# HGRN2 heads: the fifth weight slab in another slot, and the low-part subtraction on GpSimd instead of VectorE

## The chip, the core and the metric

The kernel runs on one core of one Trainium2 chip. The metric is the device time of one execution in microseconds (us). Engines are called TensorE (PE, its weight loads PEld), VectorE (DVE), ScalarE (ACT), GpSimd (POOL) and SyncE (SP, which only issues DMAs here).

## The reference, cut to what matters

One step of a diffusion backbone on 128 context tokens and 512 latent tokens, together T = 640 columns, with the same weights: a feed-forward part, a mixer, a second feed-forward part. In the mixer an HGRN2 recurrence with 8 heads stands beside a retention with 4 heads; both read projections of the same input h.

```
x = x + 0.5 * g1 * swiglu(modulate(rms_norm(x)))            # w13, w2
proj = h @ w_in                                             # all heads' inputs, 5 x 128 columns for a HGRN2 head
q, f_f, f_b, iv, gate = silu / sigmoid of a head's five parts
S_t = diag(f_t) S_(t-1) + k_t v_t^T ;  o_t = S_t^T q_t      # forwards and backwards
o_hg = head_rms(o_f + o_b) * hg_norm_w * silu(hog)
x = x + g2 * ((sigmoid(gr) * y_ret + sigmoid(gh) * y_hg) @ w_o)
x = x + 0.5 * g3 * swiglu(modulate(rms_norm(x)))
```

## The kernel before

Weights come from DRAM as 240 slabs of 128 x 1024 fp32, in the order in which they are used. SyncE loads slab n into one of three slots of `raw`. Each slab is then split in two: the high part `w_hi` is a copy in the engine's shorter format (fp32r), the low part `w_lo` is `raw - w_hi`. TensorE multiplies a slab (`project`, `products`, L335) in 8 steps over k, 6 matmuls of 320 columns each: `w_hi * h_hi`, `w_hi * h_lo`, `w_lo * h_hi`. `raw`, `w_hi` and `w_lo` share the slot number, which `PHASES` gives for each slab of a step; two accumulators (`acc`) alternate.

The class `Stream` numbers the slabs and works out the waits. `gap[name, p]` is the smallest distance, over all steps, from slab p of a phase back to the slab before it in the same slot. A load waits until slab n - gap is split (`slot_clear` against `split_done`), a split waits until TensorE is done with slab n - gap (`slot_clear` against `slab_done`). A phase's first step counts too, so the phase ahead of it can make the gap smaller. With the slots of before the gaps of the five slabs of a head are 2, 2, 4, 3, 3; slab 1 and slab 4 are both in slot 1.

Outside the HGRN2 heads GpSimd does both halves of the split (`split_slab`, L311 and L313). In the HGRN2 phase GpSimd splits the five slabs of head 0 and slab 0 of head 1 and then stands still; from then on ScalarE makes the high part (`split_hi_act`, L320) and VectorE the low part (`split_lo_dve`, L325), at fixed places of their programs, up to slab 5 of the first retention head. Then GpSimd goes on.

Body m of the heads (`hg_body_pe`, `hg_act`, `hg_dve`, eight of them) interleaves the five slab products of head m+1 with the attention work of head m. On TensorE, in order: slab 0; the transposes of v (`hg_vt_pe`, L914); k-steps 0 and 1 of slab 1; unit 0; and then units 1 to 7 with 2 to 4 k-steps between them; the transposes of k (`hg_kt_pe`), the outer products (`hg_kv_pe`), the outputs (`hg_out_pe`), and the row sums (`hg_ss_pe`, L965). A unit is ten small products that need VectorE's operands of one level (`hg_arguments` L787 to L797, then exponentials on ScalarE L730 and L731, then `hg_operands` L805) and whose result VectorE merges (`hg_score_read`, L825 and L831).

At the end of a body ScalarE copies k (L750), makes one `w_hi` (L320), runs the next head's six sigmoids, loads another table, four logarithms (`hg_start_act`), squares the outputs (L758), empties the accumulator of slab 4 (L694), and normalises. TensorE's row sums wait for those squares, and slab 0 of the next head stands behind them. VectorE meanwhile runs `hg_start_dve`, `hg_ogated` (L902), and `hg_sums_dve`: ten scans (L855), the new head's k (L859, L860) and level 0's arguments; then it writes `o_hg` (L908), which counts `hg_out`. At the start of a body ScalarE makes one `w_hi`, waits for `hg_out`, issues a DMA (`s_in`) and copies the transposed v out of `mix[0]` (L727, `hg_v`); unit 0 writes into the same `mix[0]` and so waits for that copy. VectorE at the same place makes the `w_lo` of slab 1 first (L325).

Of the kernel before, what the change touches and what calls it, by code (L numbers as in the profile page):

```python
# [28 lines left out]
F32 = mybir.dt.float32  # L29
# [7 lines left out]
KT = D_MODEL // P  # L37
# [23 lines left out]
CREDIT = 4  # L61


PHASES = []
for _f in (1, 2):
    if _f == 2:
        PHASES += [("hg", HG_HEADS, (0, 1, 2, 0, 1), (0, 1, 0, 1, 0)),
                   ("ret", RET_HEADS, (0, 1, 2, 0, 1, 2), (0, 1, 0, 1, 0, 1)),
                   ("gate", KT, (0, 1, 2, 1), (0, 1, 0, 1)),
                   ("wo", KT // 4, (0, 2, 1, 2), (0, 1, 0, 1))]  # L70
    for _c, _n in enumerate(FF_CHUNKS):
        PHASES += [(f"up{_f}{_c}", _n // 2, (0, 1, 2, 1), (0, 1, 0, 1)),
                   (f"down{_f}{_c}", KT // 4, (0, 1, 2, 1), (0, 1, 0, 1))]

# [98 lines left out]
def build(nc, d):  # L173

    ctx = ExitStack()
    with ctx:
# [144 lines left out]

        def split_lo_dve(dve, name, p, i):
            slot = ST.phase[name][1][p]
            dve.wait_ge(hi_done, ST.index(name, p, i) + 1)
            dve.tensor_tensor(w_lo[:, slot, :], raw[:, slot, :], w_hi[:, slot, :].bitcast(F32),  # L325
                              ALU.subtract).then_inc(split_done, 1)
# [394 lines left out]
        def hg_act(act, m, h, next_evac, slabs):  # L721
# [6 lines left out]
            for u in range(LEVELS):  # L728
                act.wait_ge(hg_arg, N_ARG * m + u + 1)
                act.activation(k_lev[:, u % 3, :], k_lev[:, u % 3, :], ACT.Exp)  # L730
                act.activation(e_q[:, u % 2, :], e_q[:, u % 2, :], ACT.Exp).then_inc(hg_exp, 1)  # L731
                if u in (1, 3, 5):
                    next_evac((1, 3, 5).index(u))
                if u in (0, 2, 4):
                    split_hi_act(act, *slabs[1 + (0, 2, 4).index(u)])

# [11 lines left out]
            for n in range(2):  # L748
                act.wait_ge(hg_ktok, 2 * m + n + 1)
                act.activation(k_tok[:, n].rearrange("p c t -> p (c t)"), mix_r[n][:, 0:4 * P],  # L750
                               ACT.Copy).then_inc(mixed[n], 1)
            split_hi_act(act, *slabs[4])
            if h is not None:
# [53 lines left out]
        def split_hg(pool):  # L807

            for p in range(5):
                split_slab(pool, "hg", p, 0)  # L810
            split_slab(pool, "hg", 0, 1)

        def hg_slabs(h):

            return [("hg", p, h) for p in range(1, 5)] + [("hg", 0, h + 1)]

        RET_SLABS = [("ret", p, 0) for p in range(1, 6)]

# [45 lines left out]

        def hg_dve(dve, m, h, slabs):
            split_lo_dve(dve, *slabs[0])
            for u in range(LEVELS):
                hg_arguments(dve, m, u + 1)
                hg_operands(dve, m, u)
                hg_score_read(dve, m, u)  # L870
                if u in (1, 3, 5):
                    split_lo_dve(dve, *slabs[1 + (1, 3, 5).index(u)])
            hg_arguments(dve, m, LEVELS + 1)
            hg_score_read(dve, m, LEVELS)
            hg_operands(dve, m, LEVELS)
            hg_operands(dve, m, LEVELS + 1)
            split_lo_dve(dve, *slabs[4])

# [423 lines left out]
        def _(pool):  # L1302
# [5 lines left out]
            for name, steps, slots, _ in PHASES:  # L1308
                if name == "hg":
                    split_hg(pool)  # L1310
                    pool.wait_ge(hi_done, ST.index("ret", 0, 1))
                    pool.wait_ge(split_done, ST.index("ret", 0, 1) + CREDIT)
                elif name in LAST.values():
# [85 lines left out]
        def _(act):  # L1399
# [19 lines left out]
            hg_start_act(act, 0)  # L1419
            act.wait_ge(hi_done, ST.index("hg", 1, 1))  # L1420
            with act.Fori(1, HG_HEADS) as h:
# [31 lines left out]
        def _(dve):  # L1453
# [31 lines left out]
            hg_sums_dve(dve, 0)  # L1485
            dve.wait_ge(split_done, ST.index("hg", 1, 1) + CREDIT)
            with dve.Fori(1, HG_HEADS) as h:
                hg_dve(dve, h - 1, h, hg_slabs(h))
            hg_dve(dve, HG_HEADS - 1, None, RET_SLABS)
            ret_tables_dve(dve)  # L1490
# [101 lines left out]
```

## Time and profile before

| | |
|---|---|
| time, median of 3 runs | 2042.55 us (2042.14 to 2042.76) |
| the profiled execution: time / span | 2041.4 us / 2039.5 us |
| mean granted TensorE clock | 0.976 |
| busy: PE, DVE, ACT, POOL | 94%, 49%, 25%, 40% |
| HGRN2 bodies (about 606 to 1040 us) | eight, 54.3 us each in the middle |
| chain that ended last | PE 82%, DVE 10%, issue 3%, ACT 2% |

A row of a timeline gives start, duration, engine, line, operation, the tile written and those read, and in brackets how long the engine stood idle before and what ended that. Durations of neighbouring instructions of one engine overlap by about 0.1 us, so a step is best read from one start to the next.

### The profile page before, as it was taken

To read this page: it belongs to the slowest core of one execution; us is meant where nothing else is said; L and a number is where in the kernel's file an instruction comes from. 1 tells how busy PE (TensorE), PEld (TensorE's weight loads), DVE (VectorE), ACT (ScalarE), POOL (GpSimd) and SP (SyncE) were. 2 spreads that over 40 slices of the span, in tenths; PEclk is the share of its full clock that TensorE was granted. 3 is DMA by queue.
4 is the path that set the end of the run, shared out by engine and by line. 5 is a ranking of instruction groups with operands and counts; after the bars stand their busy time and mean duration, and the time that the engine had idled before them with its cause. 6 is when DMAs were issued, how large, how long until landed. Compare 5 with 4: busy or idle time off the path is not lost.

```text
span 2039.5 us, 33687 instructions
## 1 busy us (share of the span) xinstructions
PE 1923.0 (94%) x13036; PEld 1898.0 (93%) x13036; DVE 1006.1 (49%) x1458; ACT 511.3 (25%) x727; POOL 807.7 (40%) x436
## 2 busy tenths in 40 slices
PE   5898999999789999999999998999998999999997
PEld 4898999999689999999989998999997999999996
DVE  8776577476537888888851324210134221221123
ACT  2311001001146655566642213200114010100011
POOL 5355555566720000000032233445555555455455
PEclk8999999999899999999999999999998999999999
DMA  7343243334211111111121121112221122221222
GB/s 264 153 157 112 104 165 133 136 114 148 90 54 55 57 54 46 57 57 37 56 90 62 57 62 52 61 63 82 70 75 62 62 83 76 69 82 64 81 83 83
DMA packets 52484, 176.71 MB, mean 87 GB/s; under 512 B 6848, under 2 KB 9664, under 8 KB 52032
## 3 DMA queue, kind: packets, MB, share of 16 engines
q1 hardware_dynamic: 47952, 170.11, 23.8%
q10 hardware_dynamic: 4464, 5.64, 0.8%
q8 instruction: 49, 0.80, 0.2%
q14 instruction: 19, 0.16, 0.0%
HBM read 171.00 MB, written 4.72 MB: 86 GB/s over the span
## 4 chain that ended last, share of the span: by engine, by line
PE 82%; DVE 10%; issue 3%; ACT 2%; DMA 1%; DVEq 0%; SPq 0%; ACTq 0%
PE acc L335 74%; PE mix L927 4%; DVE ada_prod L425 2%; PE mix L1216 1%; PE mix L946 1%; DVE hg_bf L855 1%; DMA ada_raw<-ada_dram 1%; DVE hg_pb L855 1%; DVE hg_lo L1109 1%; PE mix L1200 1%; ACT L713 1%; PE mix L1211 0%; DVE w_lo L325 0%; PE mix L1224 0%; DVE hg_srun L892 0%
## 5 line engine op out<-in xcount | busy, mean ns | idle before, releaser
L311 POOL TENSOR_SCALAR w_hi<-raw 128x1024 fp32r<-128x1024 f32 x200 | 243.8, 1219 | 1178.7 <-PE acc L335 1085.2
L335 PE MATMUL acc<-h_hi,w_hi 128*128 128x320 f32 x2816 | 660.0, 316 | 52.1 <-DVE h_lo L529 31.5
L335 PE MATMUL acc<-h_hi,w_lo 128*128 128x320 f32 x2816 | 644.4, 310 | 0.0
L335 PE MATMUL acc<-h_lo,w_hi 128*128 128x320 f32 x2816 | 644.2, 310 | 0.0
L335 PEld LDWEIGHTS acc<-h_hi,w_hi 128*128 128x128 f32 x2816 | 470.9, 189 | 59.7 <-issue 52.8
L313 POOL TENSOR_TENSOR w_lo<-raw,w_hi 128x1024 fp32r<-128x1024 f32 x200 | 512.6, 2563 | 16.6
L335 PEld LDWEIGHTS acc<-h_lo,w_hi 128*128 128x128 f32 x2816 | 473.7, 189 | 0.0
L335 PEld LDWEIGHTS acc<-h_hi,w_lo 128*128 128x128 f32 x2816 | 473.1, 189 | 0.0
L425 DVE CUSTOM_DVE_ANT_0 ada_prod<-ada_raw,c_row 128x1024 f32<-128x1024 f32 x130 | 229.9, 1804 | 4.2 <-DMA ada_raw<-ada_dram 1.4
L540 DVE SCALAR_TENSOR_TENSOR x<-acc,mod,x 128x128 f32 x168 | 63.2, 432 | 239.5 <-PE acc L335 238.9
L335 PE MATMUL acc<-u_hi,w_hi 128*128 128x320 f32 x704 | 163.6, 314 | 13.1 <-DVE x L540 13.0
L568 DVE TENSOR_TENSOR u_full<-gate_a,acc 128x640 f32<-128x640 f32 x44 | 36.1, 821 | 264.1 <-PE acc L335 264.0
L335 PE MATMUL acc<-u_lo,w_hi 128*128 128x320 f32 x704 | 162.6, 312 | 0.0
L335 PE MATMUL acc<-u_hi,w_lo 128*128 128x320 f32 x704 | 162.3, 312 | 0.0
L554 ACT ACTIVATE gate_a<-acc 128x640 f32<-128x640 f32 x44 | 31.0, 706 | 438.2 <-PE acc L335 438.2
L335 PEld LDWEIGHTS acc<-u_hi,w_hi 128*128 128x128 f32 x704 | 120.0, 192 | 14.3 <-issue 13.7
L570 DVE TENSOR_TENSOR u_lo<-u_full,u_hi 128x640 f32 x44 | 104.8, 2382 | 45.6 <-ACT u_hi L556 45.6
L335 PEld LDWEIGHTS acc<-u_lo,w_hi 128*128 128x128 f32 x704 | 120.2, 192 | 0.0
L335 PEld LDWEIGHTS acc<-u_hi,w_lo 128*128 128x128 f32 x704 | 119.9, 191 | 0.0
L556 ACT ACTIVATE u_hi<-u_full 128x640 f32 x44 | 32.5, 739 | 317.8 <-DVE u_full L568 317.8
L1235 DVE TENSOR_TENSOR sig_buf<-sig_buf,acc 128x640 f32<-128x640 f32 x16 | 13.1, 820 | 157.6 <-PE acc L335 157.6
L927 PE MATMUL mix<-hg_qlev,hg_klev 128*128 128x128 f32 x560 | 71.5, 275 | 0.0
(214 smaller groups left out, 1910.0 us busy)
## 6 DMA issues: line engine op xcount, KB each, us to landing
raw<-w_dram SPq DMA_DIRECT2D x240, 512.0 KB, 3.7
ada_raw<-ada_dram SPq DMA_DIRECT2D x65, 512.0 KB, 5.4
ada_pe<-ada_pe_dram SPq DMA_DIRECT2D x7, 512.0 KB, 9.7
x<-x_dram SPq DMA_DIRECT2D x2, 1280.0 KB, 10.2
y_dram<-x SPq DMA_DIRECT2D x8, 320.0 KB, 2.4
c_row<-in_c_dram SPq DMA_DIRECT2D x1, 1024.0 KB, 5.1
hg_sin<-s_hg_dram ACTq DMA_DIRECT2D x8, 128.0 KB, 2.0
out_hg_dram<-hg_sfin ACTq DMA_DIRECT2D x8, 128.0 KB, 1.7
```

Source lines behind the costliest of these rows:

```text
L311: pool.tensor_scalar(w_hi[:, slot, :], raw[:, slot, :], 1.0, 1.0, ALU.mult, ALU.mult).then_inc(hi_done, 1)
L313: pool.tensor_tensor(w_lo[:, slot, :], raw[:, slot, :], w_hi[:, slot, :].bitcast(F32), ALU.subtract).then_inc(split_done, 1)
L335: last = pe.matmul(acc[g][:, b, 0:HT], w[:, s, k * P:(k + 1) * P], tile[:, b * HT:(b + 1) * HT], start=(k == 0 and n == 0), stop=(k == k_t ...
L425: last = dve.tensor_tensor_reduce(out=ada_prod[:, e, :], in0=ada_raw[:, s, :], in1=c_row[:, e, :], scale=1.0, scalar=0.0, op0=ALU.mult, op ...
L540: last = dve.scalar_tensor_tensor(out=x[:, tile, lo:hi], in0=src, scalar=mod[:, part, tile, e:e + 1], in1=x[:, tile, lo:hi], op0=ALU.mult, ...
L554: act.activation(halves(gate_a[:]), acc_v[0], ACT.Silu).then_inc(evacuated[0], 1)
L556: act.activation(u_hi[:, j, :], u_full[:], ACT.Copy).then_inc(uhi_done, 1)
L568: dve.tensor_tensor(halves(u_full[:]), halves(gate_a[:]), acc_v[1], ALU.mult).then_inc(evacuated[1], 1)
L570: dve.tensor_tensor(u_lo[:, j, :], u_full[:], u_hi[:, j, :].bitcast(F32), ALU.subtract).then_inc(ulo_done, 1)
L713: act.preload_act_table_set("natural_log_exp_and_others")
L855: last = dve.tensor_tensor_scan(out, ones[:], g[:, c * P:(c + 1) * P], 0.0, ALU.mult, ALU.add)
L927: last = pe.matmul(mix_r[g][:, cols], ks[:, cols], qs[:, cols], start=True, stop=True)
```

## The change

- The fifth slab of an HGRN2 head (p = 4) goes into slot 2 instead of slot 1. The `down` phases use slots (0, 2, 1, 2) instead of (0, 1, 2, 1).
- In the HGRN2 bodies GpSimd makes the low part (`split_lo_pool`); VectorE no longer does. GpSimd's loop over the heads stands where it had only waited.
- The range that ScalarE and the second engine split starts one slab later: slab 1 of head 1 is split by GpSimd alone, and each body splits slabs 2, 3, 4 of its next head and slabs 0 and 1 of the one after it. For the first retention head it is slabs 2 to 5 (slabs 0 and 1 come in the body before).
- ScalarE's high parts stand at other places: slab 2 at the start of the body, slab 3 after level 1, slab 4 after level 5, slabs 0 and 1 one after the other at the end (before: one at the start, after levels 0, 2 and 4, and one at the end).

```diff
--- before.py
+++ after.py
@@ -64,13 +64,13 @@
 PHASES = []
 for _f in (1, 2):
     if _f == 2:
-        PHASES += [("hg", HG_HEADS, (0, 1, 2, 0, 1), (0, 1, 0, 1, 0)),
+        PHASES += [("hg", HG_HEADS, (0, 1, 2, 0, 2), (0, 1, 0, 1, 0)),
                    ("ret", RET_HEADS, (0, 1, 2, 0, 1, 2), (0, 1, 0, 1, 0, 1)),
                    ("gate", KT, (0, 1, 2, 1), (0, 1, 0, 1)),
                    ("wo", KT // 4, (0, 2, 1, 2), (0, 1, 0, 1))]
     for _c, _n in enumerate(FF_CHUNKS):
         PHASES += [(f"up{_f}{_c}", _n // 2, (0, 1, 2, 1), (0, 1, 0, 1)),
-                   (f"down{_f}{_c}", KT // 4, (0, 1, 2, 1), (0, 1, 0, 1))]
+                   (f"down{_f}{_c}", KT // 4, (0, 2, 1, 2), (0, 1, 0, 1))]
 
 
 class Stream:
@@ -319,10 +319,10 @@
             act.wait_ge(slab_done, ST.slot_clear(name, p, i))
             act.activation(w_hi[:, slot, :], raw[:, slot, :], ACT.Copy).then_inc(hi_done, 1)
 
-        def split_lo_dve(dve, name, p, i):
+        def split_lo_pool(pool, name, p, i):
             slot = ST.phase[name][1][p]
-            dve.wait_ge(hi_done, ST.index(name, p, i) + 1)
-            dve.tensor_tensor(w_lo[:, slot, :], raw[:, slot, :], w_hi[:, slot, :].bitcast(F32),
+            pool.wait_ge(hi_done, ST.index(name, p, i) + 1)
+            pool.tensor_tensor(w_lo[:, slot, :], raw[:, slot, :], w_hi[:, slot, :].bitcast(F32),
                               ALU.subtract).then_inc(split_done, 1)
 
         def products(pe, name, p, k, src_hi, src_lo, k_tiles=KT):
@@ -731,8 +731,8 @@
                 act.activation(e_q[:, u % 2, :], e_q[:, u % 2, :], ACT.Exp).then_inc(hg_exp, 1)
                 if u in (1, 3, 5):
                     next_evac((1, 3, 5).index(u))
-                if u in (0, 2, 4):
-                    split_hi_act(act, *slabs[1 + (0, 2, 4).index(u)])
+                if u in (1, 5):
+                    split_hi_act(act, *slabs[1 + (1, 5).index(u)])
 
             u = LEVELS
             act.wait_ge(hg_arg, N_ARG * m + u + 1)
@@ -749,7 +749,8 @@
                 act.wait_ge(hg_ktok, 2 * m + n + 1)
                 act.activation(k_tok[:, n].rearrange("p c t -> p (c t)"), mix_r[n][:, 0:4 * P],
                                ACT.Copy).then_inc(mixed[n], 1)
-            split_hi_act(act, *slabs[4])
+            for slab in slabs[3:]:
+                split_hi_act(act, *slab)
             if h is not None:
                 hg_start_act(act, h)
             act.wait_ge(hg_fin, m + 1)
@@ -808,13 +809,14 @@
 
             for p in range(5):
                 split_slab(pool, "hg", p, 0)
-            split_slab(pool, "hg", 0, 1)
+            for p in range(2):
+                split_slab(pool, "hg", p, 1)
 
         def hg_slabs(h):
 
-            return [("hg", p, h) for p in range(1, 5)] + [("hg", 0, h + 1)]
-
-        RET_SLABS = [("ret", p, 0) for p in range(1, 6)]
+            return [("hg", p, h) for p in range(2, 5)] + [("hg", p, h + 1) for p in range(2)]
+
+        RET_SLABS = [("ret", p, 0) for p in range(2, 6)]
 
         def hg_score_read(dve, m, u):
 
@@ -862,19 +864,15 @@
             dve.wait_ge(hg_query, h + 1)
             hg_arguments(dve, h, 0)
 
-        def hg_dve(dve, m, h, slabs):
-            split_lo_dve(dve, *slabs[0])
+        def hg_dve(dve, m, h):
             for u in range(LEVELS):
                 hg_arguments(dve, m, u + 1)
                 hg_operands(dve, m, u)
                 hg_score_read(dve, m, u)
-                if u in (1, 3, 5):
-                    split_lo_dve(dve, *slabs[1 + (1, 3, 5).index(u)])
             hg_arguments(dve, m, LEVELS + 1)
             hg_score_read(dve, m, LEVELS)
             hg_operands(dve, m, LEVELS)
             hg_operands(dve, m, LEVELS + 1)
-            split_lo_dve(dve, *slabs[4])
 
             dve.wait_ge(hg_dec, m + 1)
             dve.wait_ge(hg_sin_ld, 16 * (m + 1))
@@ -1308,8 +1306,11 @@
             for name, steps, slots, _ in PHASES:
                 if name == "hg":
                     split_hg(pool)
-                    pool.wait_ge(hi_done, ST.index("ret", 0, 1))
-                    pool.wait_ge(split_done, ST.index("ret", 0, 1) + CREDIT)
+                    with pool.Fori(1, HG_HEADS) as h:
+                        for slab in hg_slabs(h):
+                            split_lo_pool(pool, *slab)
+                    for slab in RET_SLABS:
+                        split_lo_pool(pool, *slab)
                 elif name in LAST.values():
                     n = {v: k for k, v in LAST.items()}[name]
                     for p in range(4):
@@ -1417,7 +1418,7 @@
             for p in range(5):
                 hg_evac(act, 0, p)
             hg_start_act(act, 0)
-            act.wait_ge(hi_done, ST.index("hg", 1, 1))
+            act.wait_ge(hi_done, ST.index("hg", 2, 1))
             with act.Fori(1, HG_HEADS) as h:
                 hg_act(act, h - 1, h, lambda p: hg_evac(act, h, p), hg_slabs(h))
             hg_act(act, HG_HEADS - 1, None, lambda p: ret_evac(act, 0, p), RET_SLABS)
@@ -1483,10 +1484,9 @@
             dve.wait_ge(masks_in, 16)
             hg_start_dve(dve, 0)
             hg_sums_dve(dve, 0)
-            dve.wait_ge(split_done, ST.index("hg", 1, 1) + CREDIT)
             with dve.Fori(1, HG_HEADS) as h:
-                hg_dve(dve, h - 1, h, hg_slabs(h))
-            hg_dve(dve, HG_HEADS - 1, None, RET_SLABS)
+                hg_dve(dve, h - 1, h)
+            hg_dve(dve, HG_HEADS - 1, None)
             ret_tables_dve(dve)
             with dve.Fori(1, RET_HEADS) as h:
                 ret_dve(dve, h - 1, False)
```

## Rows read from the trace of the kernel before

**Rows 1.** One 50 us stretch of the heads: engines' busy us, TensorE clock, DMA share

```profile
750.00:800.00 50.00, 47.54 (x349) 46.71 (x348) 40.07 (x75) 31.66 (x46) 0.00 (x0) 1.00 0.17 58
```

**Rows 2.** What TensorE's queue waited for, 600 to 1060 us: total, times, longest

```profile
PE acc L335 <- DVE w_lo L325: 19.4, 8, 7.3
```

**Rows 3.** ScalarE timeline, one head (start us, us, ..., [idle before <- releaser])

```profile
758.00 1.06 ACT L320 ACTIVATE w_hi<-raw 128x1024 fp32r<-128x1024 f32 x1
...
771.86 1.04 ACT L320 ACTIVATE w_hi<-raw 128x1024 fp32r<-128x1024 f32 x1
...
779.07 0.70 ACT L727 ACTIVATE hg_v<-mix 128x640 f32<-128x640 f32 x1 [6.17 <-DVE o_hg L908]
...
780.92 1.05 ACT L320 ACTIVATE w_hi<-raw 128x1024 fp32r<-128x1024 f32 x1
...
781.87 0.73 ACT L730 ACTIVATE hg_klev<-hg_klev 128x640 f32<-128x640 f32 x1
```

**Rows 4.** VectorE timeline, same head

```profile
772.49 1.66 DVE L855 TENSOR_TENSOR_SCAN hg_pb<-ones,hg_gb 128x128 f32<-128x128 f32 x5
774.27 0.83 DVE L859 TENSOR_TENSOR hg_kf<-hg_bf,hg_kf 128x640 f32<-128x640 f32 x1
...
777.58 0.82 DVE L908 TENSOR_TENSOR o_hg<-hg_ogated,hg_orstd 128x640 f32 x1
778.32 1.22 DVE L325 TENSOR_TENSOR w_lo<-raw,w_hi 128x1024 fp32r<-128x1024 f32 x1
```

**Rows 5.** TensorE timeline, same head: row sums, slab 1, unit 0

```profile
769.00 1.34 PE L965 MATMUL mix<-hg_osquare,ones 128*128 128x320 f32 x4 [0.72 <-ACT hg_osquare L758]
...
779.67 0.55 PE L335 MATMUL acc<-h_hi,w_hi 128*128 128x320 f32 x2 [1.74 <-DVE w_lo L325]
...
781.52 1.28 PE L927 MATMUL mix<-hg_q,hg_ksum 128*128 128x128 f32 x10
```

**Rows 6.** Level 2's operand on VectorE, and unit 3 that reads it on TensorE

```profile
790.35 0.81 DVE L805 TENSOR_TENSOR hg_qlev<-hg_q,hg_eq 128x640 f32<-128x640 f32 x1
...
792.81 1.28 PE L927 MATMUL mix<-hg_qlev,hg_klev 128*128 128x128 f32 x10
```

**Rows 7.** One line's instructions, whole span: duration min/median/max ns, first and last start

```profile
L313 POOL TENSOR_TENSOR w_lo<-raw,w_hi x200: 2343/2416/3478, 40.5 to 2013.0; 128x1024 fp32r<-128x1024 f32 x100
...
L425 DVE CUSTOM_DVE_ANT_0 ada_prod<-ada_raw,c_row x130: 1210/1225/3428, 10.8 to 526.8; 128x1024 f32<-128x1024 f32 x130
```

**Rows 8.** GpSimd and VectorE side by side in an up phase, timeline

```profile
313.39 3.26 POOL L313 TENSOR_TENSOR w_lo<-raw,w_hi 128x1024 fp32r<-128x1024 f32 x1
...
314.31 3.42 DVE L425 CUSTOM_DVE_ANT_0 ada_prod<-ada_raw,c_row 128x1024 f32<-128x1024 f32 x1
```

**Rows 9.** Two windows about a gap of TensorE: granted clock stands behind POOL

```profile
502.00:504.00 2.00, 0.00 (x0) 0.00 (x0) 1.82 (x4) 0.00 (x0) 1.86 (x1) 0.98 0.00 0
504.00:506.00 2.00, 0.85 (x3) 0.88 (x4) 2.00 (x6) 0.74 (x1) 1.96 (x1) 0.50 0.00 0
```

**Rows 10.** First head body, TensorE and VectorE timelines

```profile
613.85 0.89 PE L335 MATMUL acc<-h_hi,w_hi 128*128 128x320 f32 x2 [7.30 <-DVE w_lo L325]
...
622.27 1.28 PE L927 MATMUL mix<-hg_qlev,hg_klev 128*128 128x128 f32 x10
...
615.24 0.82 DVE L805 TENSOR_TENSOR hg_qlev<-hg_q,hg_eq 128x640 f32<-128x640 f32 x1
```

**Rows 11.** Retention's first head: GpSimd, VectorE and TensorE timelines

```profile
1048.15 1.05 POOL L311 TENSOR_SCALAR w_hi<-raw 128x1024 fp32r<-128x1024 f32 x1 [4.57 <-PE acc L335]
...
1052.80 2.41 POOL L313 TENSOR_TENSOR w_lo<-raw,w_hi 128x1024 fp32r<-128x1024 f32 x1
...
1053.58 1.78 DVE L1036 TENSOR_TENSOR ret_tmp<-ret_tmp 128x128 f32<-128x128 f32 x1 [8.94 <-ACT ret_tmp L1031]
...
1067.43 2.75 DVE L1120 TENSOR_TENSOR ret_rot<-ret_rot,ret_tmp 128x640 f32<-128x640 f32 x1
...
1070.31 2.32 PE L1185 MATMUL mix<-ret_rot 128*128 128x128 f32 x10 [5.05 <-DVE ret_rot L1120]
```

## Prediction

> **What bounds the kernel now.** The change lies in the HGRN2 heads, so I read that stretch first: the windows, then what TensorE's queue waited for, then the timelines of one head. In the windows TensorE is busy 47.54 of 50 us, VectorE 40.07, ScalarE 31.66, and GpSimd does nothing [rows 1]. TensorE is the bound, with small holes. The table of its waits names one large cause: VectorE's low part of a slab, 19.4 us in eight waits, 7.3 in the first body [rows 2], so 12.1 / 7 = 1.7 us in each of the other seven.
>
> The timeline of a head shows why. Slab 1 uses the slot of the last head's slab 4. ScalarE makes its high part at 771.86 [rows 3], but VectorE reaches the low part only behind the scans, the new k, level 0's arguments and o_hg, at 778.32 [rows 4]; slab 1's product starts at 779.67 after 1.74 us of standing, unit 0 at 781.52 [rows 5]. From unit 0 to the outer products TensorE runs densely: level 2's operand, for example, ends at 790.35 + 0.81 = 791.16, and the unit that reads it starts at 792.81, 1.65 us later [rows 6]. So a head's period is that dense part plus a chain from its end to the next unit 0. The chain runs over ScalarE (k copies, a high part at 758.00, table, sigmoids, table, logarithms, squares; the row sums wait 0.72 us for the squares [rows 3, 5]), then over VectorE to o_hg.
>
> **A second wait lies close behind.** Unit 0 also needs v copied out of the PSUM tile it writes. ScalarE does that after `hg_out`: it stood 6.17 us for o_hg, started at 779.07 and took 0.70 [rows 3]. o_hg ended at 777.58 + 0.82 = 778.40 [rows 4]. So v is free 779.77 - 778.40 = 1.4 us after o_hg, whoever makes the low part.
>
> **The change, part by part, for one head of the seven.**
>
> 1. *Slab 4 in slot 2, GpSimd for the low part.* Slab 1 is now ready in the body before. The gaps become 2, 3, 3, 3, 2; the `down` part of the change is what makes slab 1's gap 3 and not 2, since the phase's first step counts. The wait for the low part goes. If nothing else moved, slab 1 could start at 779.67 - 1.74 = 777.93, and its two k-steps end 1.85 us later at 779.8, just when v is free: unit 0 at 779.8, a gain of 1.7 us. That is the most it can bring.
>
> 2. *A second high part at the end of the body.* ScalarE does two in a row where it did one. From the start of one to the next instruction is 781.87 - 780.92 = 0.95 us [rows 3]. It stands on the chain: table, sigmoids, logarithms, squares, row sums, slab 0 and `hg_ogated` all come 0.95 later. The one taken away in the levels lay where ScalarE had idle time and gives nothing back.
>
> 3. *GpSimd beside VectorE.* In the up phases both work at once, and the trace shows what that does. GpSimd's low part takes 2416 ns in the median, at most 3478; a product of VectorE takes 1225 ns in the median, at most 3428 [rows 7]. One pair: GpSimd's starts at 313.39 and lasts 3.26, so it is held until about 314.3; VectorE's next instruction starts at 314.31, with no idle time ahead of it, and takes 3.42 instead of 1.23 [rows 8]. So GpSimd gets in between two back-to-back instructions of VectorE, and the second is held until GpSimd is done: 2.2 us lost. The low part of slab 2 now falls into the chain: ScalarE's high part moves from 771.86 to 772.8 and ends at 773.9, and VectorE is then in the second five scans, which move from 772.49 [rows 4] to 773.4 to 775.1. GpSimd comes in at a scan's end, at about 774.1, and holds VectorE for 2.3 us (between 2.19 of the pair and 2.42, GpSimd's median). No row has a scan beside GpSimd. Lower bound: the scans pass, and only the new k, from 774.27 + 0.95 = 775.2 on, is held until 773.9 + 2.4 = 776.3: 1.1 us. Below that, no hold at all: 0. I take 2.3, since the row nearest to it is a VectorE instruction with two SBUF inputs, which a scan (ones, g) is too.
>
> The low parts of slabs 0 and 1 run from about 759.1 to 763.9 and hold the first steps of `hg_start_dve` by about 1 us; ScalarE needs their results only behind six sigmoids and a table load, so this is hidden. Those of slabs 3 and 4 fall into levels 2 and 6; 2.3 us against the 1.65 us of slack [rows 6] would not be covered alone, but VectorE is freed of its own low parts there, three of 1.22 us [rows 4]. I cost them at nothing; without that cover it is up to 1 us each.
>
> So o_hg ends at 778.40 + 0.95 + 2.3 = 781.65, v is free at 783.05, unit 0 starts at 783.1 instead of 781.52: **+1.6 us per head, 7 x 1.6 = +11.2 us.** The lock eats the gain, and the bound is now the v copy, not the weights.
>
> (The Trainium skill, page "SBUF — State Buffer", section "Who interferes with whom", says that a VectorE instruction with two SBUF inputs contends with a GpSimd instruction that reads SBUF and that the later one blocks in full. The trace agrees for element-wise products, with the 3.42 us above. By that rule the scans are held as well and the sum is the one given; without it the 1.1 us bound would stand, 0.35 us per head instead of 1.6.)
>
> 4. *TensorE's clock.* TensorE would be done with slab 1's two k-steps at 777.93 + 0.95 + 1.85 = 780.7 and stand until 783.1, 2.4 us. In one gap of an up phase it does nothing in the whole window 502 to 504, and the granted clock is 0.98 there and 0.50 in the next window: it fell about 2 us into the gap, from the 2.4 to the 1.2 GHz level [rows 9]. With gaps of 1.74 us the clock stays at 1.00 [rows 1, 5]. At 2.4 us I expect a fall in about half of the seven. Price: the ten products of L1185 behind a gap of 5.05 us take 2.32 us [rows 11], ten of the same size at the upper level 1.28 [rows 5], so 1.0 more for these alone, and the low stretch need not end with them. I take 1.7 for a fall: **3.5 x 1.7 = +6 us** (0 to +12).
>
> 5. *First body.* GpSimd alone splits slab 1 of head 1, well before its use; the 7.30 us wait [rows 10] goes. TensorE then stands before unit 1 instead. Its operand was ready at 615.24 + 0.82 = 616.06 [rows 10]; minus VectorE's low part (1.2), plus the hold (2.3): 617.2 instead of a unit at 622.27, 5.0 us earlier, less about 1.5 for a clock fall in a gap of some 4 us: **-3.5 us** (-6 to -2).
>
> 6. *Retention, first head.* Slab 1's gap there becomes 3 instead of 2, so GpSimd need not wait the 4.57 us before its high part at 1048.15. The pair that ran to 1052.80 + 2.41 = 1055.2 comes 3.5 us earlier and misses L1036 at 1053.58, which it held by 1.5 us. That instruction heads a chain (tables, rotation) on which TensorE waits 5.05 us at 1070.31; with 1.5 us less, the rotation at 1067.43 (2.75 us, held by a low part) meets the 1.05 us high part instead, 1.1 more. Some 2.6 us, and in half of the cases no clock fall: **-3.5 us** (-5 to 0).
>
> The other phases: a gap of 3 instead of 4 for the third slab of `down` and of the `up` behind it changes nothing, because the second slab, which the same queue handles first, waits for a later product already (gap 2). Loads wait in the same order.
>
> **Sum.** 2041.4 + 11.2 + 6.0 - 3.5 - 3.5 = 2051.6 for the profiled execution. The median of the runs lies 1.15 above it: **2052.7 us, +0.5%.**
>
> **The rivals.**
> - *Hold without clock falls* (term 4 is 0): 2046.7. The gap of 2.4 us lies between the two lengths seen, so this is a real case. Chance 0.2, half of it within 0.2%.
> - *The scans are not held* (term 3 is 1.1 us). Unit 0 comes 0.35 later per head, +2.5, the first body gains about 5, no falls: 2042.55 + 2.5 - 5 - 3.5 = 2036.5. For it: no row with a scan beside GpSimd. Against: both inputs are in SBUF. Chance 0.15.
> - *No cost of sharing where it counts; the faster side.* GpSimd is itself kept out until the chain is over, or starts too late to matter. Only the 0.95 us of ScalarE stays: unit 0 at 780.8, 0.7 earlier per head, -5; first body -6; retention -3.5: 2028. It decides when GpSimd's low part starts after about 779. Against it: GpSimd was let in after one instruction in rows 8. Chance 0.08.
> - *More than forecast:* falls in all seven gaps, or VectorE also late in levels 2 and 6: +6 to +10, about 2061. Chance 0.12.
> - *The change does not do what it says* (slab 1 waits for slab 4 still): excluded as far as the gaps go, since they come out as 3; its time would be above 2055 and is in the case before.
>
> **How the numbers follow.** The forecast case (hold, some falls) has 0.45. A difference of 0.2% (4.1 us) is about what a measurement of this kernel can tell from no change. Slower: 0.45 x 0.95 + 0.1 + 0.12, about 0.63; faster: 0.08 + 0.11, about 0.19; the rest 0.18. The range leaves out the case at 2028 and the end of the one at 2061: 2036 to 2061.
>
> **What would show each step right or wrong.** In the profile after: no wait of TensorE for `w_lo` in the heads; instead a wait of unit 0 (L927) for `hg_v` (L727), about 2.4 us, seven times, and 1.7 us in front of the row sums. VectorE's scans or the new k (L855, L859) with a longest of 2.5 to 3 us; GpSimd's low parts of 2.4 us or slightly more in the heads; periods of the heads of 55.9 to 57.6 us instead of 54.3. If the periods are below 54.3, step 3 is wrong: either the scans are not held, or GpSimd came in elsewhere. If TensorE waits inside the levels (on L805), my cover for slabs 3 and 4 failed. If the clock stays at 1.00 in all heads, step 4 is wrong.

## The result, and the profile of the changed kernel

| | before | changed |
|---|---|---|
| median of the runs | 2042.35 us (2041.32 to 2042.76, 4 runs) | 2057.07 us (2055.72 to 2059.38, 4 runs) |
| ratio to before | | 1.0075, 95% interval 1.006 to 1.009 |
| the profiled execution: span | 2039.5 us | 2054.1 us |
| mean granted TensorE clock | 0.976 | 0.974 |

The change makes the kernel 14.7 us slower. In the page of the changed kernel, the line of the engines' busy time and the new group of GpSimd's low parts in the heads (its count, busy us, mean ns, idle time ahead):

```profile
PE 1927.0 (94%) x13036; PEld 1902.1 (93%) x13036; DVE 1017.1 (50%) x1418; ACT 509.1 (25%) x726; POOL 907.3 (44%) x477
...
L325 POOL TENSOR_TENSOR w_lo<-raw,w_hi 128x1024 fp32r<-128x1024 f32 x39 | 95.4, 2454 | 353.9 <-ACT w_hi L320 353.9
```

GpSimd makes 39 low parts at 2454 ns where VectorE made them at 1.2 us [rows 4]; nobody waits for them. What TensorE's queue waits for between 600 and 1080 us, the two rows that recur in the heads (total, times, longest):

```profile
PE mix L925 <- ACT hg_v L727: 17.2, 8, 2.3
PE mix L963 <- ACT hg_osquare L759: 11.7, 7, 1.7
```

The wait for the low part [rows 2] is gone. In its place unit 0 waits for the v copy, and the wait in front of the row sums, 0.72 us before [rows 5], is now 1.7 us. One head, engine by engine. Its clock times lie close to those of the head shown of before: the high part at the end of the body starts at 758.27 us where it started at 758.00 [rows 3], and unit 0 then comes at 783.20 instead of 781.52. ScalarE (answers rows 3):

```profile
758.27 2.00 ACT L320 ACTIVATE w_hi<-raw 128x1024 fp32r<-128x1024 f32 x2
...
773.08 1.04 ACT L320 ACTIVATE w_hi<-raw 128x1024 fp32r<-128x1024 f32 x1
...
782.45 0.70 ACT L727 ACTIVATE hg_v<-mix 128x640 f32<-128x640 f32 x1 [8.32 <-DVE o_hg L906]
```

The high parts of slabs 0 and 1 stand together at 758.27 (x2, 2.00 us). v is copied at 782.45, after 8.32 us of waiting for o_hg. VectorE (answers rows 4 and 6):

```profile
763.23 1.28 DVE L839 TENSOR_SCALAR hg_gf<-hg_gf,lb_rest 128x640 f32<-128x640 f32 x1
...
773.71 3.82 DVE L857 TENSOR_TENSOR_SCAN hg_pb<-ones,hg_gb 128x128 f32<-128x128 f32 x5
...
780.96 0.82 DVE L906 TENSOR_TENSOR o_hg<-hg_ogated,hg_orstd 128x640 f32 x1
...
787.51 3.02 DVE L806 TENSOR_TENSOR hg_qlev<-hg_q,hg_eq 128x640 f32<-128x640 f32 x1
```

The second five scans take 3.82 us where they took 1.66. The first `hg_gf` (1.28 instead of 0.55) and level 1's operand (3.02 instead of 0.82) are held too. GpSimd, which stood still here before:

```profile
759.41 4.76 POOL L325 TENSOR_TENSOR w_lo<-raw,w_hi 128x1024 fp32r<-128x1024 f32 x2 [9.68 <-ACT w_hi L320]
774.20 2.42 POOL L325 TENSOR_TENSOR w_lo<-raw,w_hi 128x1024 fp32r<-128x1024 f32 x1 [10.04 <-ACT w_hi L320]
787.27 2.58 POOL L325 TENSOR_TENSOR w_lo<-raw,w_hi 128x1024 fp32r<-128x1024 f32 x1 [10.65 <-ACT w_hi L320]
```

Its low part at 774.20 lies in the middle of the scans that begin at 773.71, the one at 787.27 in front of the operand at 787.51. TensorE (answers rows 5):

```profile
770.22 1.34 PE L963 MATMUL mix<-hg_osquare,ones 128*128 128x320 f32 x4 [1.68 <-ACT hg_osquare L759]
...
783.20 1.38 PE L925 MATMUL mix<-hg_q,hg_ksum 128*128 128x128 f32 x10 [2.30 <-ACT hg_v L727]
...
787.07 1.28 PE L925 MATMUL mix<-hg_qlev,hg_klev 128*128 128x128 f32 x10
```

So unit 0 stands 2.30 us. One line's scans over the whole run, min/median/max ns:

```profile
L857 DVE TENSOR_TENSOR_SCAN hg_pb<-ones,hg_gb x40: 393/398/2575, 605.7 to 1003.6; 128x128 f32<-128x128 f32 x40
```

In each of the seven heads one scan of 398 ns becomes some 2575: it is held 2.2 us.

The head period, from unit 0 to unit 0, was 54.33 us (54.25 to 54.35) in the six bodies behind the first. Now it is 55.84 us in three of them (the last 55.69), and 57.38 in the other three. What sets these three apart is TensorE's clock, the column behind the five busy shares (here PE, PEld, DVE, ACT, POOL and then the clock), in the windows about unit 0 at 725.83:

```profile
722.00:726.00 4.00, 1.71 (x12) 1.44 (x11) 4.00 (x9) 0.92 (x2) 0.00 (x0) 1.00 0.11 33
726.00:728.00 2.00, 2.00 (x14) 2.00 (x15) 0.96 (x3) 2.00 (x4) 0.00 (x0) 0.77 0.08 26
728.00:730.00 2.00, 2.00 (x10) 2.00 (x9) 2.00 (x5) 1.82 (x3) 0.11 (x1) 0.50 0.00 0
730.00:732.00 2.00, 2.00 (x15) 2.00 (x15) 2.00 (x2) 1.37 (x2) 2.00 (x1) 0.88 0.00 0
```

The engine stands for 2.3 us of the first window, and from about 727.1 for 3.4 us it runs at the lower level (0.50, 1.2 GHz). Such a stretch behind a gap is called a fall below. There are four in the heads, at 727.1, 839.7, 897.7 and 1010.4 us.

The sum over the span, in differences of starts of the same product in both traces:

| stretch | change, us |
|---|---|
| up to slab 0 of head 1 (596.75 instead of 598.68) | -1.9 |
| first body, up to the next unit 0, without the head term below | -2.4 |
| heads: 7 x 1.51 | +10.6 |
| four clock falls in the heads x 1.53 | +6.1 |
| last body and the start of the retention, up to the product of ret_rot | +0.1 |
| from there to the last outputs of the retention | +1.2 |
| from there to the end | +0.9 |
| together | +14.6 |

Of the change only the slots of `down` touch the first stretch, and they are not what moves it. Kernels with the old slots reach slab 0 of head 1 at 597.4 to 598.7 us, kernels with the new ones at 596.3 to 600.3, and the latest are those with the longest low stretches of the clock in the feed-forward part (54.6 us before the heads in e6_high_before_k and e9_ret_after_out, 47.8 in the changed kernel). The last two stretches were not taken apart, except that behind ret_rot the low stretch is 6.8 us long instead of 3.4.

### The profile page after: what moved, and what is told of

It reads as the page before. It is cut to its first block, busy times and chain, and to the rows that moved or that the text cites. A ratio compares the mean times of both kernels' runs of the same rounds, so it can differ in the third digit from the quotient of the medians.

```text
span 2054.1 us, 33703 instructions
## 1 busy us (share of the span) xinstructions
PE 1927.0 (94%) x13036; PEld 1902.1 (93%) x13036; DVE 1017.1 (50%) x1418; ACT 509.1 (25%) x726; POOL 907.3 (44%) x477
## 3 DMA queue, kind: packets, MB, share of 16 engines
q10 hardware_dynamic: 4464, 5.64, 0.9%
## 4 chain that ended last, share of the span: by engine, by line
PE 79%; DVE 10%; ACT 4%; issue 4%; DMA 1%; ACTq 0%; DVEq 0%; SPq 0%
PE acc L335 72%; PE mix L925 4%; DVE ada_prod L425 2%; DVE hg_pb L857 1%; PE mix L1214 1%; DMA ada_raw<-ada_dram 1%; DVE hg_bf L857 1%; DVE hg_lo L1107 1%; PE mix L1198 1%; ACT L713 0%; ACT L698 0%; PE mix L1209 0%; PE mix L1222 0%; ACT w_hi L320 0%; DVE mod L404 0%
## 5 line engine op out<-in xcount | busy, mean ns | idle before, releaser
L313 POOL TENSOR_TENSOR w_lo<-raw,w_hi 128x1024 fp32r<-128x1024 f32 x201 | 518.2, 2578 | 16.8
L325 POOL TENSOR_TENSOR w_lo<-raw,w_hi 128x1024 fp32r<-128x1024 f32 x39 | 95.4, 2454 | 353.9 <-ACT w_hi L320 353.9
```

Source lines behind the costliest of these rows:

```text
L313: pool.tensor_tensor(w_lo[:, slot, :], raw[:, slot, :], w_hi[:, slot, :].bitcast(F32), ALU.subtract).then_inc(split_done, 1)
L325: pool.tensor_tensor(w_lo[:, slot, :], raw[:, slot, :], w_hi[:, slot, :].bitcast(F32), ALU.subtract).then_inc(split_done, 1)
```

## Experiments

Each kernel is a small edit of the changed kernel or of the kernel before, run beside the kernel before on the same chip. Times are medians; "period" is unit 0 to unit 0 in most of the middle heads, without falls. Periods and falls come from one traced execution of each kernel.

| run | us | ratio to before, 95% | period | falls in the heads |
|---|---|---|---|---|
| before | 2042.4 to 2044.0 | 1 | 54.33 | 0 |
| changed | 2057.07 | 1.0075 (1.006 to 1.009) | 55.84 | 4 |
| e1_low_after_out | 2035.3 | 0.9962 (0.9951 to 0.9974) | 53.68 | 0 |
| e2_low_on_vector | 2034.49 | 0.9953 (0.9937 to 0.9969) | 53.68 | 0 |
| e3_pool_old_slots | 2047.8 | 1.0026 (1.0017 to 1.0036) | 54.91 | 2 |
| e4_fill_gap | 2047.8 | 1.0029 (1.0018 to 1.0041) | 55.84 | 0 |
| e5_v_copy_free | 2032.75 | 0.9953 (0.9936 to 0.9969) | 53.27 | 0 |
| e6_high_before_k | 2048.73 | 1.0030 (1.0019 to 1.0041) | 55.12 | 2 |
| e7_second_copy | 2048.08 | 1.0029 (1.0017 to 1.0040) | 55.28 | 0 |
| e8_three | 2026.61 | 0.9928 (0.9912 to 0.9945) | 52.55 | 0 |
| e9_ret_after_out | 2051.71 | 1.0043 (1.0026 to 1.0059) | 55.84 | 5 |
| e10_four | 2023.75 | 0.9902 (0.9885 to 0.9918) | 52.57 to 52.82 | 0 |
| e11_without_low_wait | 2021.61 | 0.9888 (0.9872 to 0.9905) | 52.57 | 0 |

### Is it the hold of the scans?

e1_low_after_out lets GpSimd begin slab 2's low part only when o_hg is done:

```diff
                     with pool.Fori(1, HG_HEADS) as h:
+                        pool.wait_ge(hg_out, h)
                         for slab in hg_slabs(h):
                             split_lo_pool(pool, *slab)
+                    pool.wait_ge(hg_out, HG_HEADS)
                     for slab in RET_SLABS:
```

> The changed kernel, but GpSimd waits for the last head's o_hg (hg_out) before it makes the low part of slab 2, so that this low part no longer meets the ten scans. Theory (the hold of the scans on the chain is the larger cost): no scan above 0.45 us, unit 0 starts 2.2 us earlier in each of seven heads (-15), TensorE's wait for the v copy shrinks from 2.3 to about 0.1 us and with it the four clock falls of the heads go (-6): about 2036 us, head period 54.3 - 0.7 = 53.6. Rival (ScalarE's second high part at the end of the body is the cost, the hold is covered): 2055 to 2058.

Measured: 2035.3 us, the period 53.68 as expected. Two of TensorE's waits and the scans' row of this kernel:

```profile
PE mix L963 <- ACT hg_osquare L759: 11.7, 7, 1.7
PE mix L925 <- ACT hg_v L727: 1.2, 1, 1.2
L857 DVE TENSOR_TENSOR_SCAN hg_pb<-ones,hg_gb x40: 394/400/404, 606.2 to 985.1; 128x128 f32<-128x128 f32 x40
```

The longest scan is 404 ns. The v copy is waited for only in the first body; in the six heads behind it TensorE stands 0.13 us, and in the last not at all. No clock falls in the heads. One wait on an engine that is not the bound takes 22 us off. That is the hold (7 x 2.16 us) and the falls behind it (6.1 us); the rival, which expected no change, is out.

e2_low_on_vector keeps slots and ScalarE's places of the change and gives the low parts back to VectorE:

```diff
+        def hg_dve(dve, m, h, slabs):
+            split_lo_dve(dve, *slabs[0])
             for u in range(LEVELS):
...
+                if u in (2, 6):
+                    split_lo_dve(dve, *slabs[1 + (2, 6).index(u)])
...
+            for slab in slabs[3:]:
+                split_lo_dve(dve, *slab)
```

> Only the slots and ScalarE's new places of the change: the low parts in the heads stay on VectorE (slab 2 at the start of the body, slab 3 after level 2, slab 4 after level 6, slabs 0 and 1 at the end). Theory: no hold at all, only the 0.95 us of ScalarE: unit 0 some 0.7 us earlier per head than in the kernel before (-5), the first body's 7.3 us wait mostly gone (-4 to -5): 2032 to 2034 us. Rival (the new slots or ScalarE's order cost the time, GpSimd is harmless): 2050 or more.

Measured: 2034.49 us, period 53.68 in five heads. The slots and the order of the change make the kernel 8 us faster than before; the engine swap on top of them costs 22 to 23.

e3_pool_old_slots does the other half alone: `split_lo_pool` in the kernel before, with the loop on GpSimd, and the old slots and places.

```diff
                     split_hg(pool)
+                    with pool.Fori(1, HG_HEADS) as h:
+                        for slab in hg_slabs(h):
+                            split_lo_pool(pool, *slab)
+                    for slab in RET_SLABS:
+                        split_lo_pool(pool, *slab)
```

> The kernel before with its old slots and ScalarE's old places, but GpSimd makes the low parts in the heads. Theory: slab 1 is ready 2.4 us after its high part, at about 775.5 on the scale of the head shown, so TensorE does not wait for it; the scans are held by 2.2 us and unit 0 waits for v, +0.5 us per head against before (+4), one clock fall in about three of seven gaps of 2.2 us (+4), the first body some 4 us shorter: 2044 to 2049 us. Rival (the engine swap alone explains the whole loss): 2055 to 2058.

Measured: 2047.8 us. The period is 54.91 us, 0.58 above before, with two falls. Its waits:

```profile
PE mix L923 <- ACT hg_v L727: 16.0, 7, 2.3
PE mix L961 <- ACT hg_osquare L758: 5.2, 7, 0.7
PE acc L335 <- POOL w_lo L325: 5.0, 1, 5.0
```

The same 2.3 us in front of unit 0 come up, with the old slots and without ScalarE's second high part. The wait for the low part is left only in the first body. So GpSimd does free slab 1 in time, even in the slot that the change gave up; what it takes away on VectorE is more.

### Is unit 0 bound by the v copy?

e5_v_copy_free takes away one wait of ScalarE at the start of a body. The copy needs the outputs of the last head to be done with the old v and s_in, and ScalarE has waited for those (`hg_o`) already:

```diff
-            act.wait_ge(hg_out, m + 1)
             act.dma_start(s_in[:], d["s_hg"][m]).then_inc(hg_sin_ld, 16)
```

> The changed kernel, but ScalarE does not wait for hg_out before it loads s_in and copies v (it has waited for the same head's outputs, hg_o, before). Theory (unit 0 is bound by the v copy, which is bound by o_hg): unit 0 starts as soon as slab 1's two k-steps are done, no wait for hg_v; TensorE then waits some 0.7 us in front of unit 1 for the operand of level 0, because the scans are still held. Unit 1 comes 1.9 us earlier per head (-13) and the falls of the heads go (-6 to -9): 2035 to 2038 us. Rival (the v copy only stands in for something else that ends at the same time): 2055 or more.

Measured: 2032.75 us, 2 us below the lower end expected.

```profile
PE mix L924 <- ACT hg_v L726: 1.2, 1, 1.2
L856 DVE TENSOR_TENSOR_SCAN hg_pb<-ones,hg_gb x40: 393/399/2575, 606.5 to 984.4; 128x128 f32<-128x128 f32 x40
```

The scans are held as long as ever (2575 ns), and yet the period is 53.27, 1.06 below that of before. So here a held scan costs nothing in itself: it costs through o_hg and the v copy behind it. I had expected a wait of 0.7 us in front of unit 1, and there is none in the heads. VectorE ends that operand at 778.36 on this kernel's scale and TensorE reads it at 778.74.

### What does the clock cost?

e4_fill_gap puts twelve unused products in front of unit 0:

```diff
             next_head(1, range(0, 2))
+            mix_free(pe, 1, Uses.hg[1] + HG1 * m)
+            for n in range(12):
+                b = n % 2
+                pe.matmul(mix[1][:, b, 0:HT], w_hi[:, 1, 0:P], h_hi[:, 0, b * HT:(b + 1) * HT], start=True, stop=True)
             hg_unit_pe(pe, m, 0)
```

> The changed kernel with twelve extra products of 320 columns on TensorE in the gap in front of unit 0 (into the free tile mix[1], never read): 1.75 us of work, in a gap of 2.3. Theory (clock falls in the heads cost about 1.5 us each, four of them, and one in the first body): unit 0 starts as late as before after o_hg, the clock stays at 1.00 in the heads, 2057 - 6 to 8 = 2049 to 2051 us, and the runs lie closer together than 3.7 us. Rival (falls cost nothing or do not depend on this gap): 2057 or a little above.

Measured: 2047.8 us, 9 us less for more work and 1.2 us below the lower end expected. The same 400 us of this kernel and of the changed one, the clock behind the five busy shares:

```profile
650.00:1050.00 400.00, 384.67 (x2800) 378.37 (x2799) 312.17 (x530) 231.31 (x334) 89.46 (x38) 1.00 0.16 52
```

```profile
650.00:1050.00 400.00, 372.34 (x2682) 366.37 (x2681) 313.42 (x533) 228.79 (x332) 83.69 (x35) 0.98 0.15 52
```

1.00 against 0.98, and all periods are 55.84: unit 0 comes no earlier, only the falls are gone. They account for 4 x 1.53 = 6.1 us. The other 3 us have gone in the first body, which takes 59.35 us from its unit 0 to the next instead of 62.40. In the changed kernel a low stretch 6.8 us long follows there from 614.4 us on. In e4_fill_gap the clock stays at 1.00 there, although TensorE still stands 3.17 us in front of unit 1:

```profile
610.00:625.00 15.00, 11.83 (x86) 11.38 (x86) 14.96 (x28) 7.97 (x12) 3.06 (x1) 1.00 0.31 106
```

The runs lie within 3.1 us, those of the changed kernel within 3.7: that expectation, of a smaller spread, was not borne out clearly.

### ScalarE's second high part

e7_second_copy adds to the kernel before one copy of the same size at the same place (a spare tile is its target, and nobody reads it):

```diff
+            if h is not None:
+                act.wait_ge(spare_done, m + 1)
+                act.activation(spare[:], h_hi[:].rearrange("p k t -> p (k t)")[:, 0:KT * P].bitcast(F32), ACT.Copy).then_inc(spare_done, 1)
             split_hi_act(act, *slabs[4])
```

> The kernel before with one extra copy of 1024 columns on ScalarE at the end of each of the first seven bodies (from h_hi into a spare tile that nobody reads), ahead of its high part. Theory (the second high part of the change costs its whole 0.95 us on the chain): the wait in front of the row sums grows from 0.73 to 1.68 us, slab 1's wait stays at 1.74, +0.95 x 7 = +6.7: 2048 to 2050 us, no clock fall in the heads. Rival (it is hidden in ScalarE's idle time): 2042 to 2043.

Measured: 2048.08 us, period 55.28, so +0.95 per head. Its waits:

```profile
PE acc L337 <- DVE w_lo L327: 19.4, 8, 7.3
PE mix L970 <- ACT hg_osquare L763: 11.7, 7, 1.7
```

The wait for the low part is what it was [rows 2], and that for the squares has grown from 0.72 to 1.7 us each.

e6_high_before_k moves slab 0's high part in the changed kernel:

```diff
             next_evac(3)
+            split_hi_act(act, *slabs[3])
             for n in range(2):
                 act.wait_ge(hg_ktok, 2 * m + n + 1)
...
-            for slab in slabs[3:]:
+            for slab in slabs[4:]:
                 split_hi_act(act, *slab)
```

> The changed kernel with ScalarE's high part of slab 0 moved ahead of the two copies of k, into a time in which ScalarE stands for TensorE; one high part less between the k copies and the sigmoids. Theory (ScalarE's chain from the k copies on is tight): the wait in front of the row sums falls from 1.68 to about 1.1 us, -0.6 us per head, 2057 - 4 = 2053 us, with the gap in front of unit 0 and its falls as they are. Rival (ScalarE's order does not matter while the scans are held): 2056 to 2058.

Measured: 2048.73 us, 4 us below the time expected. The period falls by 0.72 us to 55.12, the wait in front of the row sums from 1.7 to 1.0. That is 5 us for seven heads; this execution also had two falls in the heads instead of four (3 us).

### The retention

Step 6 of the prediction expected -3.5 us there, and nothing came. The rows of the changed kernel that answer rows 11:

```profile
1055.94 1.05 POOL L311 TENSOR_SCALAR w_hi<-raw 128x1024 fp32r<-128x1024 f32 x1
...
1056.22 1.45 DVE L906 TENSOR_TENSOR o_hg<-hg_ogated,hg_orstd 128x640 f32<-128x640 f32 x1 [4.02 <-ACT hg_orstd L766]
...
1067.38 0.29 DVE L1034 TENSOR_TENSOR ret_tmp<-ret_tmp 128x128 f32<-128x128 f32 x1 [9.72 <-ACT ret_tmp L1029]
...
1066.07 0.70 ACT L1025 ACTIVATE ret_qrows<-ret_tmp,log_gam 128x128 f32<-128x128 f32 x2 [0.83 <-DMA ret_tmp<-rows_dram]
...
1079.86 2.75 DVE L1118 TENSOR_TENSOR ret_rot<-ret_rot,ret_tmp 128x640 f32<-128x640 f32 x1
...
1082.74 2.50 PE L1183 MATMUL mix<-ret_rot 128*128 128x128 f32 x10 [5.06 <-DVE ret_rot L1118]
```

GpSimd's high part of slab 1 does come early, as the prediction had it: 4.3 us before the v transposes of the retention at 1060.20, where it stood 0.4 us behind them before. L1034, L1036 of before, is no longer held (0.29 us, not 1.78). But the high part holds o_hg (1.45 us instead of 0.82), and ScalarE issues the DMAs of the retention's tables only behind o_hg, 0.6 us later in relation to those transposes. ScalarE then also stands 0.83 us for the last of them at 1066.07. Together L1034 starts 1.4 us later than before in relation to the transposes, and the 1.5 us are used up.

The 0.83 us are not o_hg's delay alone. The low part that follows the early high part ends at 1059.94 and so frees a slot of `raw`; SyncE issues the next slab load at 1060.10, while the table DMAs run, where before it issued it 4.1 us behind the transposes. The last table now takes 5.8 us to land instead of 3.3 (its row in the DMA table, changed kernel first, then before):

```profile
1060.10 0.33 SPq L303 DMA_DIRECT2D raw<-w_dram  x1
ret_tmp<-rows_dram ACTq DMA_DIRECT2D x1, 128.0 KB, 5.8
```

```profile
ret_tmp<-rows_dram ACTq DMA_DIRECT2D x1, 128.0 KB, 3.3
```

e9_ret_after_out makes GpSimd wait for o_hg before slab 1's split, which moves that slab load back too, and leaves the heads as they are:

```diff
                         for p in range(len(slots)):
+                            if name == "ret" and p == 1:
+                                pool.wait_ge(hg_out, HG_HEADS + 1)
                             split_slab(pool, name, p, i)
```

> The changed kernel, but in the retention GpSimd waits for the last HGRN2 head's o_hg before it splits slab 1 of the second head, so that this high part no longer holds o_hg (0.63 us in the changed kernel). Theory (the 1.5 us that the retention's tables gained were given back because o_hg, and with it the table DMAs, came later and ScalarE then waited for the last of them): o_hg takes 0.82 us again, ScalarE does not wait for the rows, the first L1034 comes 1.4 us earlier in relation to TensorE, and TensorE's wait for ret_rot falls from 5.06 to between 2.4 and 3.6 us: 2054 to 2056 us. Rival (another hold takes the place, as GpSimd's later splits are tied to TensorE): the wait stays at 5.0 and the time at 2057.

Measured: 2051.71 us, 2.3 us below the lower end expected.

```profile
1059.57 1.05 POOL L311 TENSOR_SCALAR w_hi<-raw 128x1024 fp32r<-128x1024 f32 x1 [1.37 <-DVE o_hg L906]
...
1058.43 0.83 DVE L906 TENSOR_TENSOR o_hg<-hg_ogated,hg_orstd 128x640 f32<-128x640 f32 x1 [4.03 <-ACT hg_orstd L766]
...
1068.05 0.29 DVE L1034 TENSOR_TENSOR ret_tmp<-ret_tmp 128x128 f32<-128x128 f32 x1 [8.79 <-ACT ret_tmp L1029]
...
1080.38 1.44 DVE L1118 TENSOR_TENSOR ret_rot<-ret_rot,ret_tmp 128x640 f32<-128x640 f32 x1
...
1081.95 1.38 PE L1183 MATMUL mix<-ret_rot 128*128 128x128 f32 x10 [2.06 <-DVE ret_rot L1118]
```

o_hg takes 0.83 us again, the wait for ret_rot falls from 5.06 to 2.06, and the ten products behind it take 1.38 us instead of 2.50: the clock does not fall there. The wait is 3.0 us shorter and a low stretch of 6.8 us is gone; the median is 5.4 us lower. The 3.0 us are two gains: L1034 starts 1.5 us earlier in relation to the transposes (5.64 us behind them instead of 7.18), and the last product of the rotation, L1118, takes 1.44 us instead of 2.75, since it now meets GpSimd's high part and not its low part, as step 6 of the prediction had it. The last table lands in 3.3 us again. How much of the loss was o_hg's and how much the slab load's, no run separates, since this edit moves both.

### Together

e8_three joins e1, e5 and e6; e10_four adds e9; e11_without_low_wait is e10_four without the wait of e1.

> The changed kernel with three edits at once: GpSimd waits for o_hg before the low part of slab 2, the v copy does not wait for hg_out, and the high part of slab 0 stands ahead of the k copies. Theory: against the first edit alone (2035.3 us) only ScalarE's order still gives something, 0.6 us per head, since unit 0 waits for nothing any more: 2030 to 2032 us, faster than both kernels. Rival (another wait takes over, for instance level 0's operand held by the low part that now follows o_hg): 2035 or more.

Measured: 2026.61 us, 3.4 us below the lower end expected. The period of 52.55 is e5_v_copy_free's 53.27 less e6_high_before_k's 0.72: e5 was worth more than assumed.

> The three edits of e8_three and that of e9_ret_after_out together. Theory (they lie in different places of the program and add up): 2026.6 minus 4 to 5 for the retention's wait (5.1 to about 2.1 us, and a shorter clock fall) = 2021 to 2023 us, head period 52.55 us as in e8_three. Rival (the retention's gain depends on where the heads leave off): 2026 to 2027.

Measured: 2023.75 us, 2.9 less than e8_three where 4 to 5 were expected. But the kernel before took 2043.95 us beside this run and 2042.65 beside e8_three; against it the gain is 4.2 us, of the size expected. The wait for ret_rot is 2.1 us. Four of its six periods are 52.8 instead of 52.57.

> As e10_four, but GpSimd does not wait for o_hg before the low part of slab 2, so the scans are held again. Theory (a held scan costs only through o_hg and the v copy behind it; with the v copy free of o_hg the hold is covered, with some 0.4 us left in front of unit 1): scans with a longest of 2.6 us, head period 52.5 to 52.6, the same 2021 to 2023 us. Rival (the hold costs in itself): head period 53.5 or more, 2028 us or more.

Measured: 2021.61 us, 1.1% below the kernel before (0.9888, 0.9872 to 0.9905) and the fastest of all.

```profile
L857 DVE TENSOR_TENSOR_SCAN hg_pb<-ones,hg_gb x40: 391/399/2575, 606.9 to 979.9; 128x128 f32<-128x128 f32 x40
PE mix L963 <- ACT hg_osquare L759: 6.8, 7, 1.0
PE mix L925 <- ACT hg_v L726: 1.2, 1, 1.2
```

The scans are held again, and nobody minds. Against e10_four the difference is not resolved (the intervals overlap), but the period is 52.57 in all six heads: with v copied early, GpSimd's wait is not needed.

## Why the prediction was right, and where its steps were off

The forecast was 2052.7 us, slower, in a range of 2036 to 2061; measured 2057.07.

1. *The slot.* Right. The wait for the low part is gone, slab 1 is ready before it is used.
2. *ScalarE's second high part, 0.95 us per head on the chain.* Right to the hundredth: e7_second_copy puts the period at 54.33 + 0.95. The wait for the squares is 1.68 us as foretold.
3. *The hold.* Right in place and size: GpSimd comes in at 774.20 (774.1 was expected, on a scale on which this head begins 0.3 us later), one scan is held 2.2 us, unit 0 waits 2.30 us for v. The term was 1.6 per head, measured 1.51. The rival with scans that are not held is out by the 2575 ns of one scan, the one in which sharing costs nothing by e1_low_after_out. Slabs 3 and 4 cost nothing, as assumed: level 1's operand is held (3.02 us) and TensorE does not wait for it. (By the Trainium skill, "SBUF — State Buffer", section "Who interferes with whom", a VectorE instruction with two SBUF inputs contends with a GpSimd instruction that reads SBUF, and the second one to issue is blocked in full. For scans this case's trace now agrees, with 2575 against 398 ns.)
4. *The clock.* Right in kind: 3.5 falls at 1.7 us were put in, four at 1.53 came, and e4_fill_gap shows them to be the gap's. That the number fits so well is in part luck: with the same heads and the same gaps, e9_ret_after_out had five, and with gaps as long e3_pool_old_slots and e6_high_before_k had two.
5. *First body.* Half right. Unit 1 comes 5.2 us earlier (18.37 instead of 23.59 us after slab 0's start), where 5.0 was expected; TensorE's two rows of the changed kernel:

```profile
607.60 1.38 PE L925 MATMUL mix<-hg_q,hg_ksum 128*128 128x128 f32 x10 [1.23 <-ACT hg_v L727]
...
615.12 2.50 PE L925 MATMUL mix<-hg_qlev,hg_klev 128*128 128x128 f32 x10 [3.50 <-DVE hg_qlev L806]
```

But the clock's low stretch that follows the 3.50 us wait is 6.8 us long and takes back 2.8 us, not 1.5. The term was -3.5, measured -2.4. It is the price of the fall that was mis-sized, and its size is not the change's doing: in e9_ret_after_out, behind a wait of the same 3.5 us, the stretch is 3.4 us long, and the way from unit 1 to the next unit 0 takes 53.45 us instead of 54.88.

6. *Retention.* This is the step that failed: -3.5 forecast, about 0 measured, and 1.2 more behind it, where the low stretch at 1082 us is 6.8 us long and not 3.4. (That length comes either way, too: behind the same wait of 5.0 us it is 6.8 in e7_second_copy, the kernel before with one more copy, and 3.4 in e1, e3, e4 and e5.) The prediction followed the held instruction L1036 back to its own engine only. It noted the new place of GpSimd's high part, but did not ask what else stands there or starts with it: o_hg and with it the table DMAs, and the slab load that the earlier low part sets free. e9_ret_after_out shows that the gain was real and that it comes back when the split is held back.

The sum by the forecast's terms is +10.2, that by the measured ones +14.6: steps 5 and 6 (with the 1.2 behind) make 1.1 + 4.8 = 5.9 of it, steps 3 and 4 together -0.5, and the stretches outside -1.0. One sum of the chances is off: slower comes to 0.45 x 0.95 + 0.1 + 0.12 = 0.65, not 0.63, and no change to 0.16, not 0.18.

## What to carry to other kernels

- Work moved to GpSimd is not priced by its own time alone but by what it holds on VectorE: find out which instruction of the neighbour is running when it starts, and whether that instruction is on the chain. One wait that moved a 2.4 us instruction behind o_hg was worth 22 us here.
- Before a wait is removed, look for the next one that ends soon after it. The v copy stood 0.1 us behind the low part; with its needless wait gone, the changed kernel is faster than before with the scans still held (e5_v_copy_free, e11_without_low_wait).
- Where a step moves earlier, check every instruction that it now lies beside, also those with another purpose (o_hg in the retention), and every transfer that it now starts (the slab load beside the tables).

## What the runs showed of the hardware

- A gap of TensorE of 2.3 us brings its clock from the 2.4 to the 1.2 GHz level in some heads and not in others of the same execution: four of seven in the changed kernel, two of seven in e3_pool_old_slots and in e6_high_before_k, five in e9_ret_after_out. Gaps of 1.74 us (kernel before), 1.68 us (in front of the row sums) and 0.5 us (e4_fill_gap) never did. The gap's length alone does not decide: one of 2.7 us in the first body of e2_low_on_vector was followed by a fall, one of 3.17 us in that of e4_fill_gap was not, and of those of 2.1 us in the retention of e9, e10 and e11 only the one in e11 was. Each fall in the heads cost 1.53 to 1.57 us of the period.
- A transfer of 128 KB took 5.8 us to land instead of 3.3 when a slab load of 512 KB was issued 0.1 us ahead of it.
- A scan of 128 columns with two SBUF inputs is held by a GpSimd subtraction like any other (398 to 2575 ns), and a `tensor_scalar` of 640 columns is held too (`hg_gf`, 0.55 to 1.28 us). The instructions of VectorE that read PSUM beside one SBUF tile were not. VectorE's state updates in the changed kernel, beside GpSimd's pair of low parts (759.41 to 764.17):

```profile
761.68 0.60 DVE L890 SCALAR_TENSOR_TENSOR hg_srun<-hg_sin,hg_sdec,mix 128x128 f32<-128x128 f32 x2
762.20 1.12 DVE L890 SCALAR_TENSOR_TENSOR hg_srun<-hg_srun,hg_sdec,mix 128x128 f32<-128x128 f32 x4
```

  and in the kernel before, with GpSimd standing still; they take the same:

```profile
761.41 0.59 DVE L892 SCALAR_TENSOR_TENSOR hg_srun<-hg_sin,hg_sdec,mix 128x128 f32<-128x128 f32 x2
761.92 1.11 DVE L892 SCALAR_TENSOR_TENSOR hg_srun<-hg_srun,hg_sdec,mix 128x128 f32<-128x128 f32 x4
```
